# A two-layer hybrid trunk with a mixture of experts: the last round of the expert loop written out behind the loop, with a shorter last visit

## The chip, the cores and the metric

The kernel runs on one core of a Trainium2 chip. The metric is the device time of one execution in microseconds (us); the time of a kernel is the median of its runs.

## The reference, cut to what matters

Two layers, each on 128 prompt tokens and 128 sample tokens of width 1024. A layer has an attention part (three kinds of heads) and then a feed-forward part in which each token is sent to 8 of 64 experts of width 256, besides one expert that all share. All is float32, and the experts' weights (3 MB for each expert) are read from HBM once a layer.

```python
def moe_ffn(h, w_router, b_router, w_gate, w_up, w_down, ws_gate, ws_up, ws_down):
    ...
    _, eidx = lax.top_k(jnp.where(emask, sel, -jnp.inf), TOP_K)
    ...
    gates = jnp.zeros((T, N_EXPERTS), jnp.float32).at[jnp.arange(T)[:, None], eidx].set(w_sel)
    hid = jax.nn.silu(jnp.einsum('td,edf->tef', t, w_gate)) * jnp.einsum('td,edf->tef', t, w_up)
    routed = jnp.einsum('tef,efd->td', hid * gates[:, :, None].astype(hid.dtype), w_down)
    shared = (jax.nn.silu(t @ ws_gate) * (t @ ws_up)) @ ws_down
    return (routed + shared).reshape(shp)
```

## The kernel before

Every engine has its own program, written by hand, and the programs meet in counting semaphores. A layer runs its attention part, its router, and then the experts in *visits*. A visit handles two or three experts at once: their chosen tokens stand side by side in the 128 rows of one tile. The form says how the rows are split ("two": 64 and 64, "three": 64, 32 and 32, "top": 96 and 32). Seven visits stand in the code one after another (`VISITS`). The other 48 experts are handled in rounds of three visits (`ROUND`: three, three and two experts), 8 experts a round. The rounds are a loop on each engine that takes part (`Fori(FIRST_ROUND, last_round)`), from round 2 to the number of rounds that VectorE computed and that each engine loads into a register (`n_visits`). With these inputs there are six rounds in each layer, so 25 visits in a layer.

A visit `t` (`b` is its place in the round) does this on TensorE (PE), in this order:

- the gate and the up products of its experts into PSUM bank 4 (line 1010), each after a wait for the weights' DMA;
- the **gather**: rows of x are picked for the three visits ahead by products with a 0/1 matrix (`gather`, line 976). A round gathers the eight column blocks of its successor, three, two and three in a visit; ScalarE and VectorE copy them to `gathered` (lines 1255 and 1749);
- the two **transposes** of `hidden` (line 1036). `hidden` is made by ScalarE (silu, line 1270) and VectorE (line 1744), and ScalarE copies the transposed rows back to SBUF (`hiddenT`, line 1287);
- the **scatter** of the visit before (line 992): its outputs `y_hi` and `y_lo` are sent back to their tokens and summed in PSUM banks 0 to 3;
- the **scatter preparation** of the next visit (`scatter_prep`, line 984), which VectorE turns into `put` and `slot_gate` (`slots_of`, lines 1701 and 1703);
- the down product (line 1051), which ScalarE and VectorE split into `y_hi` (line 1290) and `y_lo` (line 1757).

On VectorE a visit also has the **choice** (`choose`, lines 1691 and 1694): the 0/1 matrices for a visit further on. It stands between `slots_of` and the two `y_lo`.

Behind the loop PE scatters the last visit's outputs (line 1084), and ScalarE, VectorE and GpSimd (POOL) normalise the sum and add it to x. In layer 0 this is followed by layer 1's attention part: PE modulates with `w_ada` (line 816), transposes x (line 624) and multiplies with `w_in` (line 794), whose blocks ScalarE first splits into a high part (line 1139) and VectorE into a low part (line 1334).

SyncE (SP) issues all weight loads in one queue. A load of an expert into one of four slots waits until PE has finished with that slot (`freed`). At the end of layer 0 the same queue goes on with layer 1's blocks: the first waits for the last visit but one, the third block that is loaded (`m == 4`) for the last down product.

Of the kernel before, what the change touches and what calls it, by code (L numbers as in the profile page):

```python
# [122 lines left out]
def program(nc, io):  # L123
# [143 lines left out]
    with ctx:  # L267
# [144 lines left out]
        def _(sp):  # L412
# [5 lines left out]
            for l in range(DEPTH):  # L418
# [59 lines left out]
                for a in range(SLOTS, 16, 2):  # L478
                    pair = (a, a + 1)
                    for name, by in (("w_gate", "gate_mm"), ("w_up", "gu_mm")):  # L480
                        for n in pair:
                            freed(by, user[n - SLOTS] + 1)
                            load_expert(sp, l, n, experts[n], name, user[n])
                    if a == SLOTS:
                        sp.wait_ge(table_ready, l + 1)
                        sp.wait_ge(sht_mm, l + 1)
                    if a + 2 < 16:
                        experts.update({n: expert_of(n - FIRST_FREE) for n in (a + 2, a + 3)})
                    else:
                        last_round = sp.value_load(n_visits[0:1, 0:1], min_val=LAST_ROUND, max_val=MOST)  # L490
                    for n in pair:
                        freed("down_mm", 2 * (user[n - SLOTS] + 1))
                        load_expert(sp, l, n, experts[n], "w_down", user[n])
                    if a == SLOTS:
                        sp.dma_start(shared_down_w[:, :], rows(io["ws_down"][l])).then_inc(shared_in, 16)

                with sp.Fori(FIRST_ROUND, last_round) as q:

# [118 lines left out]
        def _(pe):  # L617
# [211 lines left out]
            for l in range(DEPTH):  # L829
# [164 lines left out]

                def visit(q, b, form, ns, loads, extra=(), inside={}):

# [19 lines left out]
                    if first:  # L1016
                        pe.wait_ge(S["picked"], FIXED)
                        pe.wait_ge(table_ready, l + 1)
                    else:
                        pe.wait_ge(S["picked"], t + (AHEAD + 1))  # L1020
# [8 lines left out]
                    if not first:  # L1029
                        pe.wait_ge(S["ylo_done"], of_round(q, 6, 2 * (b + 1)))  # L1030
                    for j, bank, done in zip(GATHERED[(b + 1) % 3], (5, 6, 7), ("ga_a", "ga_d", "ga_c")):
                        gather(j, FIXED - 1 if first else 0, AHEAD, bank, 0).then_inc(S[done], 1)
                    pe.wait_ge(S["hid_done"], t + 1)
                    for j in range(FT):
# [3 lines left out]
                    if extra:  # L1038
                        pe.wait_ge(extra_ready, len(EXTRA) * l + t + 1)
                    if not first:  # L1040
                        scatter(b % 3, type(q) is int and q == 0 and b == 0)
                    pe.wait_ge(S["hidT_done"], t + 1)
                    scatter_prep((b + 2) % 3)
                    pe.wait_ge(S["xg_a"], t + 2)
                    pe.wait_ge(S["xg_d"], t + 1)
                    pe.wait_ge(S[f"dn_in{b}"], loads)
# [28 lines left out]
                pe.wait_ge(table_ready, l + 1)  # L1075
                last_round = pe.value_load(n_visits[0:1, 0:1], min_val=LAST_ROUND, max_val=MOST)
                with pe.Fori(FIRST_ROUND, last_round) as q:
                    for b, (form, ks) in ROUND.items():
                        visit(q, b, form, ks, loaded_in_round(q, b))
                for n in range(2):  # L1080
                    pe.wait_ge(S["ylo_done"], last_round * 6 + (n + 1))
                    for g in range(NG):
# [8 lines left out]
        def _(act):  # L1091
# [117 lines left out]
            for l in range(DEPTH):  # L1209
# [56 lines left out]

                def visit(q, b, extra=(), first=False):
                    t, js, a = of_round(q, 3, b + 1), GATHERED[(b + 1) % 3], FIXED - 1 if first else 0
                    act.wait_ge(S["gu_mm"], t + 1)
                    run(silu[:, :], PS[:, 4, 0:F], ACT.Silu).then_inc(S["silu_done"], 1)  # L1270
                    if extra:
# [7 lines left out]
                        last.then_inc(extra_ready, 1)  # L1279
                    act.wait_ge(S["ga_a"], t + 5)  # L1280
                    last = gathered(js[0:1], a, AHEAD, 5)
                    if len(js) == 3:
                        act.wait_ge(S["ga_c"], of_round(q, 2, {0: 2, 2: 3}[b]))
                        last = gathered(js[2:3], a, AHEAD, 7)
                    last.then_inc(S["xg_a"], 1)
                    act.wait_ge(S["ht_mm"], t + 1)
# [7 lines left out]
                act.wait_ge(table_ready, l + 1)  # L1294
                last_round = act.value_load(n_visits[0:1, 0:1], min_val=LAST_ROUND, max_val=MOST)
                with act.Fori(FIRST_ROUND, last_round) as q:
                    for b in ROUND:
                        visit(q, b)
                act.wait_ge(acc_done, NG * l + 1)
                sum_squares(4 * l + 3, lambda g: PS[:, 2 * g:2 * g + 2, :].rearrange("p a n -> p (a n)"))  # L1300
# [3 lines left out]
        def _(dve):  # L1304
# [223 lines left out]
            for l in range(DEPTH):  # L1528
# [187 lines left out]
                step(v.tensor_copy(overflow_at, PS[es, 7, 449:452]))  # L1716
                step(v.tensor_scalar(n_visits[0:1, 0:1], PS[0:1, 7, 452:453], 4.0 * LAST_ROUND + 3.0, None, ALU.add))
                settled()
# [15 lines left out]

                def visit(q, b, following, form, position, n, first=False):


                    t, a = of_round(q, 3, b + 1), FIXED - 1 if first else 0
                    if not first:
                        codes = codes_of(position, n)  # L1740
# [5 lines left out]
                    if first:  # L1746
                        codes = codes_of(position, n)
                    dve.wait_ge(S["ga_d"], t + 1)
                    v.tensor_copy(xgT[:, a:, GATHERED[slot][1], :], PS[:, 6, 0:(AHEAD - a) * P].rearrange("p (u s) -> p u s", u=AHEAD - a))\
                        .then_inc(S["xg_d"], 1)  # L1750
                    dve.wait_ge(S["put_mm"], t + 2)
                    slots_of((b + 2) % 3, following)
                    choose((b + 2) % 3, form, codes)
                    for n, bank in enumerate((6, 5)):
# [7 lines left out]
                last_round = dve.value_load(n_visits[0:1, 0:1], min_val=LAST_ROUND, max_val=MOST)  # L1762
                with dve.Fori(FIRST_ROUND, last_round) as q:
                    for b in ROUND:
                        form, ks = ROUND[(b + 1) % 3]
                        visit(q, b, form, form, q * 8 + (ks[0] + (16 if b == 2 else 8) - FIRST_FREE), len(ks))
                post_norm(4 * l + 3, lambda g: PS[:, 2 * g:2 * g + 2, :].rearrange("p a n -> p (a n)"), BCAST * 4 * (l + 1),
# [97 lines left out]
```

## Time and profile before

| | us |
|---|---|
| median of 3 runs | 1336.33 |
| range of the 3 runs | 1332.15 to 1336.51 |
| the profiled execution | 1336.02 |
| its span in the trace | 1334.2 |
| TensorE matmul busy | 1159.8 (87% of the span) |
| VectorE busy | 439.8 (33%) |
| ScalarE busy | 302.4 (23%) |

The span is the stretch that the trace covers; the time of the same execution is 1.8 us longer. The mean granted clock of TensorE was 0.96 of full speed. The weight loads moved 491 MB, and the core's 16 DMA engines were busy for 0.9 of the span.

### The profile page before, as it was taken

The page shows a single profiled execution, that of the slowest core. Times are in us where ns is not written, and L with a number is a line of the kernel's source. Part 1 is how long each engine was busy: PE and PEld are TensorE (multiplying, and loading weights), DVE is VectorE, ACT ScalarE, POOL GpSimd, SP SyncE. Part 2 cuts the span into 40 slices and gives each one's busy share as a digit, 9 for nine tenths or more (in the row PEclk, how much of TensorE's full clock was granted, in tenths as well). Part 3 has the DMA queues.
Part 4 walks back from the last instruction along what each step waited for, and adds up shares of the span by engine and source line. Part 5 has one row for each costly group of instructions (what it writes and reads, how often), then busy time and mean ns, then how long its engine had stood idle before and what let it go on. Part 6 is the DMA issues. An engine that isn't in the chain of part 4 may idle for free.

```text
span 1334.2 us, 25927 instructions
## 1 busy us (share of the span) xinstructions
PE 1159.8 (87%) x10206; PEld 726.1 (54%) x10206; DVE 439.8 (33%) x1216; ACT 302.4 (23%) x566; POOL 69.3 (5%) x85
## 2 busy tenths in 40 slices
PE   5998999999888887978899989999988888787876
PEld 4775766645454453544468776565544454453543
DVE  0645565222212212212246474622122212212213
ACT  1623542211111111111144355211111111111111
POOL 0230020000000000000033002000000000000000
PEclk9998999999898899989899999999999999999998
DMA  9789587999999999999994947689999999999994
GB/s 365 265 328 400 210 357 293 414 412 392 420 421 422 421 422 422 422 422 421 422 401 168 361 169 307 250 366 420 413 420 420 422 421 422 421 422 422 422 422 198
DMA packets 86319, 497.67 MB, mean 373 GB/s; under 512 B 7728, under 2 KB 7728, under 8 KB 36336
## 3 DMA queue, kind: packets, MB, share of 16 engines
q1 hardware_dynamic: 84416, 491.48, 90.3%
q0 software_dynamic: 1840, 5.31, 1.0%
q8 instruction: 44, 0.72, 0.2%
q14 instruction: 19, 0.16, 0.0%
HBM read 494.14 MB, written 2.62 MB: 372 GB/s over the span
## 4 chain that ended last, share of the span: by engine, by line
PE 49%; DMA 43%; ACT 2%; SPq 2%; DVE 1%; issue 1%; POOL 0%; DVEq 0%; ACTq 0%
DMA weights<-in_w_up 40%; PE PS L1010 19%; PE PS L794 11%; PE PS L1051 4%; PE PS L976 3%; PE PS L947 2%; PE PS L992 2%; PE PS L816 2%; DMA weights<-in_w_ada 2%; DMA weights<-in_w_in 2%; PE PS L969 1%; SPq L448 1%; PE PS L767 1%; PE PS L760 1%; PE PS L898 1%
## 5 line engine op out<-in xcount | busy, mean ns | idle before, releaser
L1010 PE MATMUL PS<-weights,gathered 128*32 128x256 f32 (+1 forms) x5248 | 401.8, 415 | 129.1 <-DMA weights<-in_w_up 89.4
L1010 PEld LDWEIGHTS PS<-weights,gathered 128*32 128x32 f32 (+1 forms) x5248 | 226.7, 125 | 320.4 <-DMA weights<-in_w_up 106.4
L1051 PE MATMUL PS<-weights,hiddenT 128*32 128x512 f32 (+1 forms) x1312 | 185.1, 601 | 0.9 <-issue 0.6
L1744 DVE SCALAR_TENSOR_TENSOR hidden<-PS,slot_gate,silu 128x256 f32<-128x256 f32 x50 | 24.2, 484 | 482.7 <-ACT silu L1270 482.7
L1270 ACT ACTIVATE silu<-PS 128x256 f32<-128x256 f32 x50 | 19.2, 384 | 507.6 <-PE PS L1010 507.6
L976 PE MATMUL PS<-pick_rows,x_parts 128*128 128x384 f32 (+2 forms) x640 | 119.1, 335 | 0.0
L976 PEld LDWEIGHTS PS<-pick_rows,x_parts 128*128 128x128 f32 x640 | 102.6, 188 | 21.1 <-issue 20.9
L794 PE MATMUL PS<-weights_split,hT_high 128*128 128x512 f32 x448 | 108.2, 395 | 5.2 <-ACT hT_high L1120 2.6
L1290 ACT ACTIVATE y_hi<-PS 128x512 fp32r<-128x512 f32 x100 | 59.7, 597 | 226.5 <-PE PS L1051 226.5
L1051 PEld LDWEIGHTS PS<-weights,hiddenT 128*32 128x32 f32 (+1 forms) x1312 | 50.9, 116 | 96.0 <-issue 91.2
L794 PEld LDWEIGHTS PS<-weights_split,hT_high 128*128 128x128 f32 x448 | 82.9, 188 | 26.8 <-issue 8.4
L1757 DVE TENSOR_TENSOR y_lo<-PS,y_hi 128x512 fp32r<-128x512 f32 x100 | 69.2, 692 | 81.2 <-ACT y_hi L1290 81.2
L1334 DVE TENSOR_TENSOR weights_split<-weights,weights_split 128x4096 fp32r<-128x4096 f32 x14 | 63.3, 4544 | 19.6 <-ACT weights_split L1139 19.6
L545 POOL TENSOR_SCALAR rstd<-sum_squares 128x1 f32<-128x1 f32 x16 | 10.9, 679 | 1085.0 <-ACT h L1153 1074.2
L992 PE MATMUL PS<-y_hi,put 128*128 128x512 f32 x192 | 63.7, 413 | 0.0
L992 PE MATMUL PS<-y_lo,put 128*128 128x512 f32 x192 | 59.4, 391 | 0.0
L1701 DVE CAST put<-PS 128x256 fp32r<-128x256 f32 x52 | 22.1, 424 | 107.7 <-PE PS L984 107.7
L1255 ACT ACTIVATE gathered<-PS 128x384 f32<-128x384 f32 (+2 forms) x92 | 44.8, 492 | 54.2 <-PE PS L976 54.0
L794 PE MATMUL PS<-weights_split,hT_low 128*128 128x512 f32 x224 | 54.5, 395 | 0.0
L816 PE MATMUL PS<-weights,c_columns 128*32 128x256 f32 x768 | 46.6, 394 | 7.4 <-DMA weights<-in_w_ada 7.4
L1139 ACT ACTIVATE weights_split<-weights 128x4096 fp32r<-128x4096 f32 (+1 forms) x14 | 49.1, 3510 | 10.6 <-DMA weights<-in_w_in 10.5
L794 PEld LDWEIGHTS PS<-weights_split,hT_low 128*128 128x128 f32 x224 | 42.2, 189 | 9.8
(273 smaller groups left out, 956.6 us busy)
## 6 DMA issues: line engine op xcount, KB each, us to landing
weights<-in_w_gate SPq DMA_DIRECT2D x128, 1024.0 KB, 13.3
weights<-in_w_up SPq DMA_DIRECT2D x128, 1024.0 KB, 15.3
weights<-in_w_down SPq DMA_DIRECT2D x128, 1024.0 KB, 15.3
weights<-in_w_ada SPq DMA_DIRECT2D x24, 2048.0 KB, 13.7
weights<-in_w_in SPq DMA_DIRECT2D x9, 2048.0 KB, 11.2
weights<-in_w_out SPq DMA_DIRECT2D x4, 2048.0 KB, 16.0
weights<-in_w_in SPq DMA_DIRECT2D x2, 1024.0 KB, 24.3
weights<-in_ws_gate SPq DMA_DIRECT2D x2, 1024.0 KB, 4.8
```

What stands on the lines that cost most here:

```text
L794: last = mm(PS[:, banks[g], :], rows_[:, j, g, :], w[:, j * HALF:(j + 1) * HALF], start=start and j == 0, stop=w is lo and j == KT - 1, sk ...
L816: last = mm(PS[32 * q:32 * q + 32, bank, 0:QUARTER], cb[:, jj, :, :].rearrange("p g c -> p (g c)"), w[:, j, q * QUARTER:(q + 1) * QUARTER] ...
L947: last = mm(PS[:, 2 + g, :].rearrange("p (a n) -> p a n", a=2), hT[:, j, g, :], wsg[:, :, j, :], start=j == 0, stop=j == KT - 1, skip_grou ...
L976: last = mm(PS[:, bank, at:at + (z - a) * P].rearrange("p (u s) -> p u s", u=z - a), x2[:, g, part, j, :], pickr[:, a:z, g, :], start=(g, ...
L992: mm(PS[:, 2 * g + n, :], put[:, u, g * T:(g + 1) * T], y[:, n * HALF:(n + 1) * HALF], start=first and part == 0, stop=False, skip_group_c ...
L1010: last = mm(PS[a:z, 4, half * F:(half + 1) * F], xgT[:, (b + 1) % 3, j, a:z], w[e][:, half, j, :], start=j == 0, stop=j == KT - 1, tile_po ...
L1051: last = mm(PS[a:z, bank, :], hidT[:, j, a:z], w[e][:, j, n * HALF:(n + 1) * HALF], start=j == 0, stop=j == FT - 1, tile_position=(0, a), ...
L1139: run(hi, w, ACT.Copy).then_inc(w_high, 1)
L1255: return run(xgT[:, a:z, js[0]:js[-1] + 1, :], PS[:, bank, 0:len(js) * n].rearrange("p (j u s) -> p u j s", j=len(js), u=z - a), ACT.Copy)
L1290: run(yhi[:, n * HALF:(n + 1) * HALF], PS[:, bank, :], ACT.Copy).then_inc(S["yhi_done"], 1)
L1334: v.tensor_tensor(lo, w, hi.bitcast(f32), ALU.subtract).then_inc(w_low, 1)
L1757: v.tensor_tensor(ylo[:, cols], PS[:, bank, :], yhi[:, cols].bitcast(f32), ALU.subtract).then_inc(S["ylo_done"], 1)
```

## The change

The loops of PE, ScalarE and VectorE now end one round earlier (`at_end` is the old end less one), and the last round stands behind each loop as code of its own, with the register `at_end` in the place of the loop's counter. SP keeps its loop over all rounds. The last visit of that last round is marked `final`. In it PE has no gather and no scatter preparation, ScalarE and VectorE have no copies of gathered rows, VectorE has no `slots_of` and no `choose`, and the waits that belonged to them are gone. The scatter of the visit before stands ahead of the transposes instead of behind them.

```diff
@@ SyncE
-                        last_round = sp.value_load(n_visits[0:1, 0:1], min_val=LAST_ROUND, max_val=MOST)
+                        at_end = sp.value_load(n_visits[0:1, 0:1], min_val=LAST_ROUND - 1, max_val=MOST - 1)
...
+                last_round = sp.snap(at_end + 1)
                 with sp.Fori(FIRST_ROUND, last_round) as q:
@@ TensorE, visit
-                    for j, bank, done in zip(GATHERED[(b + 1) % 3], (5, 6, 7), ("ga_a", "ga_d", "ga_c")):
+                    for j, bank, done in () if final else zip(GATHERED[(b + 1) % 3], (5, 6, 7), ("ga_a", "ga_d", "ga_c")):
                         gather(j, FIXED - 1 if first else 0, AHEAD, bank, 0).then_inc(S[done], 1)
+                    if final:
+                        scatter(b % 3, False)
                     pe.wait_ge(S["hid_done"], t + 1)
...
-                    if not first:
+                    if not first and not final:
                         scatter(b % 3, type(q) is int and q == 0 and b == 0)
                     pe.wait_ge(S["hidT_done"], t + 1)
-                    scatter_prep((b + 2) % 3)
-                    pe.wait_ge(S["xg_a"], t + 2)
-                    pe.wait_ge(S["xg_d"], t + 1)
+                    if not final:
+                        scatter_prep((b + 2) % 3)
+                        pe.wait_ge(S["xg_a"], t + 2)
+                        pe.wait_ge(S["xg_d"], t + 1)
@@ TensorE, behind the visits
-                last_round = pe.value_load(n_visits[0:1, 0:1], min_val=LAST_ROUND, max_val=MOST)
-                with pe.Fori(FIRST_ROUND, last_round) as q:
+                at_end = pe.value_load(n_visits[0:1, 0:1], min_val=LAST_ROUND - 1, max_val=MOST - 1)
+                with pe.Fori(FIRST_ROUND, at_end) as q:
                     for b, (form, ks) in ROUND.items():
                         visit(q, b, form, ks, loaded_in_round(q, b))
+                for b, (form, ks) in ROUND.items():
+                    visit(at_end, b, form, ks, loaded_in_round(at_end, b), final=b == 2)
                 for n in range(2):
-                    pe.wait_ge(S["ylo_done"], last_round * 6 + (n + 1))
+                    pe.wait_ge(S["ylo_done"], at_end * 6 + (n + 7))
@@ ScalarE
+                    if not final:
+                        act.wait_ge(S["ga_a"], t + 5)
+                        last = gathered(js[0:1], a, AHEAD, 5)
...
+                with act.Fori(FIRST_ROUND, at_end) as q:
                     for b in ROUND:
                         visit(q, b)
+                for b in ROUND:
+                    visit(at_end, b, final=b == 2)
@@ VectorE
+                    if not final:
+                        dve.wait_ge(S["ga_d"], t + 1)
...
+                        dve.wait_ge(S["put_mm"], t + 2)
+                        slots_of((b + 2) % 3, following)
+                        choose((b + 2) % 3, form, codes)
...
+                with dve.Fori(FIRST_ROUND, at_end) as q:
                     for b in ROUND:
-                        form, ks = ROUND[(b + 1) % 3]
-                        visit(q, b, form, form, q * 8 + (ks[0] + (16 if b == 2 else 8) - FIRST_FREE), len(ks))
+                        visit_in_round(q, b)
+                for b in ROUND:
+                    visit_in_round(at_end, b, b == 2)
```

This is what stands on TensorE in the last visit of layer 1 before, from the end of the up product to the end of the loop. The names are those of the semaphores and buffers above; `pick_rows,x_parts` is the gather, `const,hidden` the transposes, `y_hi,put` and `y_lo,put` the scatter, `pick` the scatter preparation.

```order
L1010 MATMUL PS<-weights,gathered 64x256 x15
L976 MATMUL PS<-pick_rows,x_parts 128x384 [waits ylo_done_1]
L976 MATMUL PS<-pick_rows,x_parts 128x384 x11
L1036 MATMUL PS<-const,hidden 128x128 [waits hid_done_1]
L1036 MATMUL PS<-const,hidden 128x128
L992 MATMUL PS<-y_hi,put 128x512 x2
L992 MATMUL PS<-y_lo,put 128x512 x2
L992 MATMUL PS<-y_hi,put 128x512 x2
L984 MATMUL PS<-pick 128x137 [waits hidT_done_1]
L1051 MATMUL PS<-weights,hiddenT 64x512 [waits dn_in2_1,xg_d_1,xg_a_1]
L1051 MATMUL PS<-weights,hiddenT 64x512 x7
L1077 COMPARE_AND_BRANCH
```

And the same place now (line 1011 is the up product, 993 the scatter, 1039 the transposes, 1055 the down product, 1090 the scatter behind the last visit):

```order
L1011 MATMUL PS<-weights,gathered 64x256 x15
L1031 REGISTER_ALU
L993 MATMUL PS<-y_hi,put 128x512 [waits ylo_done_1]
L993 MATMUL PS<-y_hi,put 128x512
L993 MATMUL PS<-y_lo,put 128x512 x2
L993 MATMUL PS<-y_hi,put 128x512 x2
L1039 MATMUL PS<-const,hidden 128x128 [waits hid_done_1]
L1039 MATMUL PS<-const,hidden 128x128
L1055 MATMUL PS<-weights,hiddenT 64x512 [waits dn_in2_1,hidT_done_1]
L1055 MATMUL PS<-weights,hiddenT 64x512 x7
L1090 MATMUL PS<-y_hi,put 128x512 [waits ylo_done_1]
```

Twelve gather products and two preparation products are gone, the eight scatter products stand directly behind the up product, and nothing stands any longer between the transposes and the down product, which itself waits for `hidT_done`.

On ScalarE the last visit before reads:

```order
L1270 ACTIVATE silu<-PS 128x256 [waits gu_mm_1]
L1280 REGISTER_ALU
L1255 ACTIVATE gathered<-PS 128x3x128 [waits ga_a_1]
L1283 REGISTER_ALU
L1255 ACTIVATE gathered<-PS 128x3x128 [waits ga_c_1]
L1287 ACTIVATE hiddenT<-PS 128x256 [waits ht_mm_1]
L1289 REGISTER_ALU
```

and now:

```order
L1275 REGISTER_ALU
L1276 ACTIVATE silu<-PS 128x256 [waits gu_mm_1]
L1294 ACTIVATE hiddenT<-PS 128x256 [waits ht_mm_1]
L1296 REGISTER_ALU
L1297 ACTIVATE y_hi<-PS 128x512 [waits down_mm_1]
```

The two copies of gathered rows between the silu and the copy of the transposed rows are gone.

## Rows read from the trace of the kernel before

**Rows 1.** The page: its head.
```profile
span 1334.2 us, 25927 instructions
```

**Rows 2.** The chain that ended last, in order of time: start us, us, what.
```profile
1297.34 13.51 DMA weights<-in_w_up
...
1314.57 2.32 PE PS L976 x12
```

**Rows 3.** Timeline, last visit of layer 1: start us, us, engine, line, operation.
```profile
1314.50 2.06 PEld L976 LDWEIGHTS PS<-pick_rows,x_parts 128*128 128x128 f32 x12 [0.39 <-issue]
...
1315.03 0.48 DVE L1744 SCALAR_TENSOR_TENSOR hidden<-PS,slot_gate,silu 128x256 f32<-128x256 f32 x1 [8.98 <-ACT silu L1270]
...
1316.55 0.38 PEld L1036 LDWEIGHTS PS<-const,hidden 128*128 128x128 f32 x2
...
1316.84 0.31 PEld L992 LDWEIGHTS PS<-y_hi,put 128*128 128x128 f32 x2
...
1318.81 0.12 PEld L984 LDWEIGHTS PS<-pick 128*128 128x128 bf16 x2 [0.27 <-issue]
...
1319.03 3.65 PE L1051 MATMUL PS<-weights,hiddenT 128*64 128x512 f32 x16
```

**Rows 4.** Timeline, the visit before it, with two gathered blocks.
```profile
1298.42 0.37 PEld L1036 LDWEIGHTS PS<-const,hidden 128*128 128x128 f32 x2
...
1299.02 0.38 ACT L1287 ACTIVATE hiddenT<-PS 128x256 f32<-128x256 f32 x1 [0.43 <-PE PS L1036]
```

**Rows 5.** Timeline, first visit of layer 1; last row: window, busy, PEclk, DMA.
```profile
862.55 0.32 PEld L1036 LDWEIGHTS PS<-const,hidden 128*128 128x128 f32 x2 [0.86 <-DVE hidden L1744]
...
863.10 0.38 ACT L1287 ACTIVATE hiddenT<-PS 128x256 f32<-128x256 f32 x1 [0.95 <-PE PS L1036]
863.59 0.14 PEld L984 LDWEIGHTS PS<-pick 128*128 128x128 bf16 x2 [0.73 <-issue]
...
864.22 6.52 PE L1051 MATMUL PS<-weights,hiddenT 128*64 128x512 f32 x16 [0.21 <-issue]
...
864.00:865.00 1.00, 0.79 (x3) 0.33 (x4) 0.95 (x6) 0.00 (x0) 0.00 (x0) 0.50 1.02 410
```

**Rows 6.** The chain at the end of layer 0 and behind it.
```profile
674.21 2.31 PE PS L976 x12
...
693.84 1.09 PE PS L624 x8
```

**Rows 7.** Line 454, issues from 668 to 669 us: durations ns, start us, landing.
```profile
L454 SPq DMA_DIRECT2D weights<-in_w_ada x1: 499/499/499, 668.1 to 668.1; - x1
L454 SPq DMA_DIRECT2D weights<-in_w_in x1: 3719/3719/3719, 668.6 to 668.6; - x1
...
DMA to landing us min/median/max: 17.6/20.1/22.5
```

**Rows 8.** Timeline behind layer 0's last visit.
```profile
684.84 3.66 PE L816 MATMUL PS<-weights,c_columns 128*32 128x256 f32 x64
...
690.80 0.66 PE L775 MATMUL PS<-const,mod_raw 128*128 128x128 f32 x4 [0.38 <-DVE x L1405]
...
691.84 3.61 ACT L1139 ACTIVATE weights_split<-weights 128x4096 fp32r<-128x4096 f32 x1
...
697.23 0.63 ACT L1120 ACTIVATE hT_high<-hT_full 128x512 fp32r<-128x512 f32 x1
...
699.33 4.03 PE L794 MATMUL PS<-weights_split,hT_high 128*128 128x512 f32 x16
```

**Rows 9.** Visits without and in the loop (timeline), instruction fetches, a small load.
```profile
954.87 7.09 PE L1010 MATMUL PS<-weights,gathered 128*32 128x256 f32 x128
...
1025.34 3.66 PE L1010 MATMUL PS<-weights,gathered 128*32 128x256 f32 x64 [0.95 <-DMA weights<-in_w_gate]
...
q8 instruction: 44, 0.72, 0.2%
...
cache_dk<-in_cache_diff_k POOLq DMA_DIRECT2D x2, 256.0 KB, 6.3
```

More of the change, by code:

```diff
@@ L993, in scatter, with visit @@
                                    start=first and part == 0, stop=False, skip_group_check=True)
-                def visit(q, b, form, ns, loads, extra=(), inside={}):
+                def visit(q, b, form, ns, loads, extra=(), inside={}, final=False):
                     t, tiles, first = of_round(q, 3, b + 1), TILES[form], q == -1 if type(q) is int else False
@@ L1018, in visit @@
                         pe.wait_ge(table_ready, l + 1)
-                    else:
+                    elif not final:
                         pe.wait_ge(S["picked"], t + (AHEAD + 1))
@@ L1265, in _, with visit @@
                 run(shT[:, :, :, :], PS[:, 2, :].rearrange("p (g j t) -> p g j t", g=NG, j=FT), ACT.Copy).then_inc(shT_ready, 1)
-                def visit(q, b, extra=(), first=False):
+                def visit(q, b, extra=(), first=False, final=False):
                     t, js, a = of_round(q, 3, b + 1), GATHERED[(b + 1) % 3], FIXED - 1 if first else 0
@@ L1279, in visit @@
                         last.then_inc(extra_ready, 1)
[L1280 to L1285, printed above, removed]
+                    if not final:
+                        act.wait_ge(S["ga_a"], t + 5)
+                        last = gathered(js[0:1], a, AHEAD, 5)
+                        if len(js) == 3:
+                            act.wait_ge(S["ga_c"], of_round(q, 2, {0: 2, 2: 3}[b]))
+                            last = gathered(js[2:3], a, AHEAD, 7)
+                        last.then_inc(S["xg_a"], 1)
                     act.wait_ge(S["ht_mm"], t + 1)
@@ L1294, in _ @@
                 act.wait_ge(table_ready, l + 1)
-                last_round = act.value_load(n_visits[0:1, 0:1], min_val=LAST_ROUND, max_val=MOST)
-                with act.Fori(FIRST_ROUND, last_round) as q:
+                at_end = act.value_load(n_visits[0:1, 0:1], min_val=LAST_ROUND - 1, max_val=MOST - 1)
+                with act.Fori(FIRST_ROUND, at_end) as q:
                     for b in ROUND:
                         visit(q, b)
+                for b in ROUND:
+                    visit(at_end, b, final=b == 2)
                 act.wait_ge(acc_done, NG * l + 1)
@@ L1716, in _ @@
                 step(v.tensor_copy(overflow_at, PS[es, 7, 449:452]))
-                step(v.tensor_scalar(n_visits[0:1, 0:1], PS[0:1, 7, 452:453], 4.0 * LAST_ROUND + 3.0, None, ALU.add))
+                step(v.tensor_scalar(n_visits[0:1, 0:1], PS[0:1, 7, 452:453], 4.0 * (LAST_ROUND - 1) + 3.0, None, ALU.add))
                 settled()
@@ L1733, in _, with visit @@
                     choose(t % 3, form, codes_of(ns[0] - FIRST_FREE, len(ns)))
-                def visit(q, b, following, form, position, n, first=False):
+                def visit(q, b, following, form, position, n, first=False, final=False):
                     t, a = of_round(q, 3, b + 1), FIXED - 1 if first else 0
-                    if not first:
+                    if not first and not final:
                         codes = codes_of(position, n)
@@ L1747, in visit @@
                         codes = codes_of(position, n)
[L1748 to L1753, printed above, removed]
+                    if not final:
+                        dve.wait_ge(S["ga_d"], t + 1)
+                        v.tensor_copy(xgT[:, a:, GATHERED[slot][1], :], PS[:, 6, 0:(AHEAD - a) * P].rearrange("p (u s) -> p u s", u=AHEAD - a))\
+                            .then_inc(S["xg_d"], 1)
+                        dve.wait_ge(S["put_mm"], t + 2)
+                        slots_of((b + 2) % 3, following)
+                        choose((b + 2) % 3, form, codes)
                     for n, bank in enumerate((6, 5)):
@@ L1761, in _, with visit_in_round @@
                     visit(*round_of(t), visit_of(t + 1)[0], form, ns[0] - FIRST_FREE, len(ns), t == 0)
-                last_round = dve.value_load(n_visits[0:1, 0:1], min_val=LAST_ROUND, max_val=MOST)
-                with dve.Fori(FIRST_ROUND, last_round) as q:
+                at_end = dve.value_load(n_visits[0:1, 0:1], min_val=LAST_ROUND - 1, max_val=MOST - 1)
+                def visit_in_round(q, b, final=False):
+                    form, ks = ROUND[(b + 1) % 3]
+                    visit(q, b, form, form, q * 8 + (ks[0] + (16 if b == 2 else 8) - FIRST_FREE), len(ks), final=final)
+                with dve.Fori(FIRST_ROUND, at_end) as q:
                     for b in ROUND:
-                        form, ks = ROUND[(b + 1) % 3]
-                        visit(q, b, form, form, q * 8 + (ks[0] + (16 if b == 2 else 8) - FIRST_FREE), len(ks))
+                        visit_in_round(q, b)
+                for b in ROUND:
+                    visit_in_round(at_end, b, b == 2)
                 post_norm(4 * l + 3, lambda g: PS[:, 2 * g:2 * g + 2, :].rearrange("p a n -> p (a n)"), BCAST * 4 * (l + 1),
```

## The prediction, made before the changed kernel ran

> **What bounds the kernel now.** I read the chain that ended last first, in order of time, because the change touches only one round in each layer. In the middle of the expert phase each step of that chain is a load of expert weights, and PE only waits for it. The last such load lands at 1310.85, where its row ends [rows 2]: 1297.34 + 13.51. Behind it nothing is loaded any more, and the chain runs over PE: up product, gather 2.32, transposes, scatter, preparation, down product (3.65 from 1319.03 [rows 3]), and then the last scatter and the norm. So a microsecond taken from PE in the last visit is one taken from the end. The same link, gather 2.31 at 674.21, stands on the chain at the end of layer 0 [rows 6], and the chain goes on over PE into layer 1 (693.84). The reader is to see that the two last visits are on the path, and that the other 48 visits, or at least those that wait for weights, are not.
>
> **The first two visits of the written-out round** do the same work as before. PE waits for weights in them; in the round boundary of the loop that I show, it stood 0.95 us until the gate weights landed [rows 9]. I cost them at nothing. What hides them is that wait; if it were gone, a longer visit would count in full.
>
> **The last visit, step by step** (layer 1's numbers). Before, PE's weight loads begin the gather at 1314.50, the transposes at 1316.55, the scatter at 1316.84, the preparation at 1318.81, and the down product starts at 1319.03 [rows 3].
> - The gather takes 1316.55 − 1314.50 = 2.05 of PE's stream, transposes 0.29, scatter 1318.81 − 1316.84 = 1.97, preparation 0.22. Together 4.53.
> - Now the scatter starts at 1314.50 and ends at 1316.47. `hidden` is ready at 1315.03 + 0.48 = 1315.51, so its wait costs nothing; the scatter covers it with 0.96 to spare.
> - The transposes start at 1316.47. From their first weight load to ScalarE's copy I take the visit before, where ScalarE had just one copy of gathered rows and was free: 1299.02 − 1298.42 = 0.60, and the copy takes 0.38 [rows 4]. From the copy's end to PE's next instruction: 863.59 − (863.10 + 0.38) = 0.11 [rows 5], the one place where PE really stood for this copy.
> - The down product starts at 1316.47 + 0.60 + 0.38 + 0.11 = 1317.56, against 1319.03. **The gain is 1.47 us**, not the 2.27 of the work removed: 0.8 goes into a new wait of PE for `hiddenT`, which the scatter used to cover.
>
> Bounds for this term: the whole way from transposes to the next PE instruction was 1.04 in the first visit [rows 5] instead of my 1.09, which gives 1.52; if the transposes take what they took in the last visit before ScalarE started (0.16 more, since ScalarE was busy with a gathered copy until then), 1.31. I take 1.47, since the two copies are gone. A gain above 2.27 is excluded, since no more work is taken out.
>
> What is queued behind the new wait is the down product alone, and for that `y_hi`, `y_lo` and the last scatter, all on the path and all already shifted. The work taken from ScalarE and VectorE stood off the path: VectorE's choice ended before the first `y_lo` had to start, so it gives nothing. No DMA is removed or moved. SP's loop is the same; its wait of the third block of layer 1 for the last down product is met 1.47 earlier, but the queue is full then.
>
> **Does layer 0's gain reach the end?** What follows there needs loads that were issued long before and come out of a full queue, so they won't land earlier. The second half of `w_ada` lands at 668.1 + 17.6 = 685.7, and `w_in`'s first block at 668.6 + 22.5 = 691.1 [rows 7].
> - PE's modulation starts at 684.84 and needs the second half after half of its 3.66, at 686.67 [rows 8]. Shifted by 1.47 it needs it at 685.20, and waits 0.5. Behind it PE stood 0.38 until 690.80 for line 775, so PE reaches it about 0.1 late; it stands idle again behind it, before the transposes of line 624.
> - ScalarE's split starts at 691.84 [rows 8]. Shifted it would start at 690.37 and must wait until 691.1, so it moves by only 0.7. PE first needs its results at 699.33; the high rows of the first group come out of ScalarE at 697.23 + 0.63 = 697.86 [rows 8]. That leaves 1.47 of reserve, and 0.8 of it is used.
> So all of the 1.47 should pass. If the split gates it instead, only 691.84 − 691.1 = 0.7 passes. From there, every load of layer 1 waits for PE until the expert phase, so it shifts with PE, and the saturated stream then starts 1.47 earlier.
>
> **Sum:** 2 × 1.47 = 2.94. The profiled execution took 1336.02, of which 1334.2 is span [rows 1]; 1336.02 − 2.94 = 1333.08. The median of the three runs is 0.3 above the profiled one, so 1333.1 to 1333.4; I say **1333.2**. That is 0.22% less, under the 0.5% that a measurement of this kernel can tell from no change (its three runs alone lie 4.4 apart).
>
> **Rivals.**
> 1. *Layer 0's gain is swallowed* by the loads that don't move. For it: 685.7 and 691.1 both fall inside the shifted need. Against it: reserve of a few tenths remains behind each. It gives 1336.3 − 1.47 − 0 to 0.7 = 1334.1 to 1334.9.
> 2. *The clock of TensorE falls in the new wait.* In layer 1's first visit PE stood 0.86 for `hidden` and then for `hiddenT`, the granted clock went to 0.50 (1.2 GHz), and 16 down products took 6.52 instead of 3.65 [rows 3, 5]. In the changed last visit there is one wait of 0.8 instead of two, behind 2 us of dense scatter. If it happened in both layers, 2 × 2.87 = 5.7 is lost against 2.94: 1339.1, slower by 0.2%. In one layer: 1336.2. The Trainium skill, TensorE: Matmul & The Clock Gate, section "What's actually happening", has a clock gate that follows how busy PE has been of late, and so speaks against every new idle stretch; the first visit's row agrees with it, while the last visit here has less idle time around it.
> 3. *The other side: the code behind the loop isn't there when PE reaches it.* The written-out round is fetched from memory while the weight stream fills the DMA engines. The trace has 44 fetches of 0.72 MB together, so 16 KB each, and a small load in a busy stretch took 6.3 from issue to landing [rows 9]. If one such fetch stood open in the last visit on PE in both layers, behind the last weights, 2 × 6.3 = 12.6 is lost: 1333.4 + 12.6 = 1346, slower by 0.7%. It turns the gain into a loss from a stall of 1.5 a layer, and into more than 0.5% from 4.8. Against it: the seven visits ahead of the loop are such straight code too, and there 128 products run in 7.09 without a gap while DMA is full [rows 9].
> 4. *A loop turn less is worth something.* If the branch back to the loop's start cost PE a stall, one of six would be gone. The gap there is 0.95 and ended with the weights' landing [rows 9], so it is worth at most 0.95 a layer if it were on the path: 1331.4. In the trace it isn't. The Trainium skill, Runtime: NRT & Kernel Launch, section "Instruction fetch mechanics", says that a taken branch out of the fetched window stalls for the target's fetch, and that straight code is fetched ahead; by that page the change can only gain here, and the trace bears out its second half.
> 5. *The change does nothing*, because PE's order in the last visit doesn't set its end (a DMA of `w_down` landing late would). But the down product starts 0.22 behind the preparation's first weight load [rows 3], so such a wait had no room: 1336.3.
>
> **Chances.** As forecast 0.58, layer 0 swallowed 0.20, clock 0.07 (mostly one layer), code fetch 0.06, loop turn 0.04, nothing 0.03, other 0.02. Only the fetch gives slower by over 0.5%; faster by over 0.5% needs 6.7 and could come only from the spread of runs. So faster 0.03, same 0.91, slower 0.06. The range holds the first two cases, the one-layer clock case and the runs' own spread (the lowest run before less 2.94 is 1329.2; a median seldom lies so low): 1330.0 to 1337.0.
>
> **What would show it.** In the changed trace: the down product of the last visit starts 3.06 behind the scatter's first weight load, in both layers (1.47 less than now); PE stands 0.7 to 0.8 for `hiddenT`; its clock is 1.00 there; VectorE has only `hidden` and two `y_lo` in that visit. Behind layer 0 the first product with `w_in` starts 1.47 earlier, counted from the landing of the last up weights, and ScalarE's split only 0.7 earlier. The last up weights of layer 1 land about 1.5 earlier than 1310.9, which is layer 0's gain passed on. I'm wrong if that landing doesn't move, if down products take over 5 us, or if PE has a gap in the last round that ends with nothing the profile names.

## The result: 0.2 to 0.5% less, more than forecast

The changed kernel takes 1329.33 us (median of 13 runs, 1327.49 to 1332.17), the kernel before 1333.89 beside it (13 runs, 1329.61 to 1339.88). The ratio is 0.9961, with a 95% interval of 0.9947 to 0.9975: between 3.3 and 7.1 us less. The forecast was 1333.2 in a range of 1330.0 to 1337.0, so the time lies below the range, and the 2.94 less that stood behind it is below this interval.

The profiled execution of the changed kernel took 1328.08 us. First its page: the head, the busy times and the fetches.

```profile
span 1326.3 us, 25777 instructions
PE 1164.4 (88%) x10178; PEld 725.9 (55%) x10178; DVE 434.3 (33%) x1188; ACT 301.1 (23%) x562; POOL 69.3 (5%) x85
...
q8 instruction: 51, 0.84, 0.3%
```

The span is 7.9 us shorter [rows 1], more than the medians differ (4.56). The 7.9 must not be divided among the edits before it is known how much two traces of one kernel differ (the first experiment). The chain that ended last, at the end of layer 1:

```profile
1293.84 10.79 DMA weights<-in_w_up
...
1304.67 3.67 PE PS L1011 x32
1308.34 2.05 PE PS L993 x8
1310.39 0.24 PE PS L1039 x2
...
1310.65 0.39 ACT hiddenT L1294
...
1311.09 3.68 PE PS L1055 x16
```

The gather (2.32 in [rows 2]) has left the chain, and ScalarE's copy of the transposed rows has come onto it. The same place in the timeline, against [rows 3]:

```profile
1308.27 0.30 PEld L993 LDWEIGHTS PS<-y_hi,put 128*128 128x128 f32 x2 [0.39 <-issue]
...
1308.81 0.48 DVE L1753 SCALAR_TENSOR_TENSOR hidden<-PS,slot_gate,silu 128x256 f32<-128x256 f32 x1 [6.42 <-ACT silu L1276]
...
1310.00 0.43 PEld L1039 LDWEIGHTS PS<-const,hidden 128*128 128x128 f32 x2
...
1310.65 0.38 ACT L1294 ACTIVATE hiddenT<-PS 128x256 f32<-128x256 f32 x1 [1.88 <-PE PS L1039]
1311.09 3.65 PE L1055 MATMUL PS<-weights,hiddenT 128*64 128x512 f32 x16 [0.47 <-ACT hiddenT L1294]
```

From the first weight load behind the up product to the down product it is 1311.09 − 1308.27 = 2.82, and 4.53 before. I call this the distance of a last visit. The granted clock stayed at 1.00 (2.4 GHz) over the new wait (columns: window, busy of PE, PEld, DVE, ACT, POOL, PEclk, DMA share, GB/s):

```profile
1308.00:1311.00 3.00, 2.62 (x14) 1.81 (x10) 0.48 (x1) 0.73 (x2) 0.00 (x0) 1.00 0.11 46
```

Behind layer 0's last visit, against [rows 8]:

```profile
683.99 1.93 PE L817 MATMUL PS<-weights,c_columns 128*32 128x256 f32 x32 [0.66 <-DMA weights<-in_w_ada]
...
689.31 3.62 ACT L1145 ACTIVATE weights_split<-weights 128x4096 fp32r<-128x4096 f32 x1 [0.83 <-DMA weights<-in_w_in]
...
695.89 4.08 PE L795 MATMUL PS<-weights_split,hT_high 128*128 128x512 f32 x16
```

Both waits that the prediction worked out are there: PE for the second half of `w_ada` (0.66, forecast 0.5), ScalarE for the first block of `w_in` (0.83). The last up weights of layer 1 landed at 1293.84 + 10.79 = 1304.63, against 1310.85 before: 6.2 earlier, where 1.5 was forecast. And a place that the prediction did not look at, layer 1's first visit, on VectorE and PE:

```profile
857.10 0.30 DVE L1700 TENSOR_TENSOR pick<-const,slot_of 128x128 bf16<-128x128 f32 x1 [2.15 <-issue]
...
858.79 0.50 PE L1039 MATMUL PS<-const,hidden 128*128 128x128 f32 x2 [0.35 <-DVE hidden L1753]
...
860.49 3.65 PE L1055 MATMUL PS<-weights,hiddenT 128*64 128x512 f32 x16 [0.34 <-issue]
```

Here the down product took 3.65, and 6.52 before with the clock at 0.50 [rows 5]; and PE stood 0.35 for `hidden`. In the trace of before the same two engines read:

```profile
860.85 0.30 DVE L1691 TENSOR_TENSOR pick<-const,slot_of 128x128 bf16<-128x128 f32 x1 [2.52 <-issue]
...
862.55 0.51 PE L1036 MATMUL PS<-const,hidden 128*128 128x128 f32 x2 [0.72 <-DVE hidden L1744]
```

VectorE's stop ahead of the first choice, which ends with nothing that the profile names, was 2.52 and is 2.15; PE's wait for `hidden` shrank with it. Is that chance, or the change?

### The profile page after: what moved, and what is told of

It is laid out like the page before. It is cut to its first block, busy times and chain, and to the rows that moved or that the text cites. A ratio compares the mean times of both kernels' runs of the same rounds, so it can differ in the third digit from the quotient of the medians.

```text
span 1326.3 us, 25777 instructions
## 1 busy us (share of the span) xinstructions
PE 1164.4 (88%) x10178; PEld 725.9 (55%) x10178; DVE 434.3 (33%) x1188; ACT 301.1 (23%) x562; POOL 69.3 (5%) x85
## 4 chain that ended last, share of the span: by engine, by line
PE 53%; DMA 39%; ACT 2%; SPq 2%; DVE 1%; issue 1%; POOL 0%; DVEq 0%; ACTq 0%
DMA weights<-in_w_up 36%; PE PS L1011 22%; PE PS L795 11%; PE PS L1055 5%; PE PS L977 3%; PE PS L993 2%; PE PS L948 2%; PE PS L817 2%; DMA weights<-in_w_ada 2%; DMA weights<-in_w_in 2%; PE PS L970 1%; SPq L448 1%; PE PS L768 1%; PE PS L761 1%; PE PS L899 1%
## 5 line engine op out<-in xcount | busy, mean ns | idle before, releaser
L1011 PE MATMUL PS<-weights,gathered 128*32 128x256 f32 (+1 forms) x5248 | 414.3, 427 | 116.4 <-DMA weights<-in_w_up 87.9
L1011 PEld LDWEIGHTS PS<-weights,gathered 128*32 128x32 f32 (+1 forms) x5248 | 231.7, 128 | 314.7 <-DMA weights<-in_w_up 104.7
L1055 PE MATMUL PS<-weights,hiddenT 128*32 128x512 f32 (+1 forms) x1312 | 182.3, 596 | 1.7 <-ACT hiddenT L1294 0.9
L977 PE MATMUL PS<-pick_rows,x_parts 128*128 128x384 f32 (+2 forms) x616 | 114.3, 335 | 0.0
L977 PEld LDWEIGHTS PS<-pick_rows,x_parts 128*128 128x128 f32 x616 | 98.6, 188 | 20.3 <-issue 20.1
```

Of the source, the lines that this page charges most:

```text
L977: last = mm(PS[:, bank, at:at + (z - a) * P].rearrange("p (u s) -> p u s", u=z - a), x2[:, g, part, j, :], pickr[:, a:z, g, :], start=(g, ...
L1011: last = mm(PS[a:z, 4, half * F:(half + 1) * F], xgT[:, (b + 1) % 3, j, a:z], w[e][:, half, j, :], start=j == 0, stop=j == KT - 1, tile_po ...
L1055: last = mm(PS[a:z, bank, :], hidT[:, j, a:z], w[e][:, j, n * HALF:(n + 1) * HALF], start=j == 0, stop=j == FT - 1, tile_position=(0, a), ...
```

## The experiments

Eleven runs were made: eight new kernels, the kernel before once more and the changed kernel twice more. Theory A: the change is worth what its two last visits lose (1.7 us each, 3.4 in all), and the rest is spread. Theory B: the whole measured difference of 5.2 us comes from the change, a good part of it at another place. Differences in time are ratios times the 1334 us of before, where no medians are named.

**The kernel before against itself, and the changed kernel again.** No edit.

> The kernel before itself, timed against itself. Theory A (the two last visits gain 1.7 us each, the rest of the measured gain is spread of the runs and of TensorE's clock): ratio 1.000 with an interval of about 0.002 on either side, and in this second trace the stretch of layer 1 between its first product with w_in and the first wait for loop weights, 277.9 us before, is shorter if the first visit's down product runs at full clock (3.65 instead of 6.52). Theory B (the change gains about 1.8 us more somewhere else): ratio 1.000 as well, and the fall of the clock in layer 1's first visit is there again.

> The changed kernel once more, for a second interval and a second trace. Theory A: 3.4 us less than before, ratio 0.9975, with 1.7 us in each last visit. Theory B: 5.2 us less, ratio 0.996.

Measured: before against itself 0.9993 (0.998 to 1.0005). Changed: 0.9969 (0.9955 to 0.9984), 2.1 to 6.0 us less, which holds both theories. The copy's trace has the 2.52 again, and the clock fell again in layer 1's first visit; the changed kernel's second trace has 2.16, and a fall:

```profile
862.26 0.29 DVE L1691 TENSOR_TENSOR pick<-const,slot_of 128x128 bf16<-128x128 f32 x1 [2.52 <-issue]
...
865.63 5.35 PE L1051 MATMUL PS<-weights,hiddenT 128*64 128x512 f32 x16 [0.32 <-issue]
```

```profile
856.56 0.30 DVE L1700 TENSOR_TENSOR pick<-const,slot_of 128x128 bf16<-128x128 f32 x1 [2.16 <-issue]
...
859.93 5.02 PE L1055 MATMUL PS<-weights,hiddenT 128*64 128x512 f32 x16 [0.21 <-issue]
```

So the stop of VectorE goes with the kernel, and the fall of the clock does not: it comes with either. This sets how far two spans can be compared: the fall there cost 0 to 2.9 us.

**Only the written-out round.** Edit, on each of the three engines:

```diff
-                    visit(at_end, b, form, ks, loaded_in_round(at_end, b), final=b == 2)
+                    visit(at_end, b, form, ks, loaded_in_round(at_end, b), final=False)
```

> The last round is written out behind the loops, but its last visit is a full one as in the loop. Theory A: nothing, ratio 1.000, down product 4.53 us behind the first weight load that follows the up product. Theory B (leaving the loop one round earlier is itself worth something): ratio 0.9986, 1.8 us less. Theory C (fetches of code behind the loop stall): slower.

Measured: 0.9992 (0.9979 to 1.0004), no change that can be told; the 1.8 us less of theory B (0.9986) lie inside the interval too. The distance is 4.52, as before. VectorE's stop is 2.15 here too, though nothing of the work has changed: it goes with the written-out code, not with the short visit. But a second stop comes, so that `hidden` gains less (PE waited 0.62 for it):

```profile
859.69 0.29 DVE L1700 TENSOR_TENSOR pick<-const,slot_of 128x128 bf16<-128x128 f32 x1 [2.15 <-issue]
...
860.77 0.23 DVE L1700 TENSOR_TENSOR pick<-const,slot_of 128x64 bf16<-128x64 f32 x1 [0.17 <-issue]
```

Theory C falls: in no trace has PE, ScalarE or VectorE an idle stretch of over 0.1 us in the last round that the profile puts down to nothing. Nor did the loop turn that is saved give anything: PE's wait for the gate weights at the start of the last round is 0.91 to 0.98 in both layers of all 13 traces, with and without the loop.

**Without the move of the scatter.** The last visit stays short, but its scatter stands behind the transposes:

```diff
-                    if final:
-                        scatter(b % 3, False)
                     pe.wait_ge(S["hid_done"], t + 1)
...
-                    if not first and not final:
+                    if not first:
```

> The last visit without gather, preparation and choice, but with its scatter behind the transposes as in the other visits. The transposes then wait for hidden (ready about 1.0 us after the up product), the scatter's 1.73 us come behind them and cover the copy of the transposed rows. Theory A: the down product starts about 1.05 + 0.43 + 1.73 = 3.2 us behind the end of the up product instead of 2.82, so the move of the scatter is worth 0.4 us a layer, 0.8 in all; ratio to before 0.998. Theory B: 0.9966.

Measured: 0.9967 (0.9951 to 0.9984), an interval that holds the 0.998 expected under theory A, and 0.9966. The timing can't tell this kernel from the changed one, the trace can:

```profile
1306.48 3.67 PE L1011 MATMUL PS<-weights,gathered 128*64 128x256 f32 x32 [1.04 <-DMA weights<-in_w_up]
...
1311.25 0.48 PE L1037 MATMUL PS<-const,hidden 128*128 128x128 f32 x2 [1.10 <-DVE hidden L1751]
...
1313.49 3.65 PE L1053 MATMUL PS<-weights,hiddenT 128*64 128x512 f32 x16
```

From the last up product's start to the down product it is 7.01, against 6.42 in the changed kernel and 8.14 before. So leaving work out is worth 1.13 in a last visit, and the move 0.59, more than the 0.4 expected.

**The move alone.** Gather, preparation, copies and choice stay, the scatter goes ahead of the transposes:

```diff
-                    for j, bank, done in () if final else zip(GATHERED[(b + 1) % 3], (5, 6, 7), ("ga_a", "ga_d", "ga_c")):
+                    for j, bank, done in zip(GATHERED[(b + 1) % 3], (5, 6, 7), ("ga_a", "ga_d", "ga_c")):
...
-                    if not final:
-                        scatter_prep((b + 2) % 3)
+                    scatter_prep((b + 2) % 3)
```

> The last visit keeps its gather, preparation, copies and choice; only its scatter stands ahead of the transposes. Theory A (a scatter that no longer covers the copy of the transposed rows costs PE a wait of about 0.7): the down product starts 2.05 (gather) + 1.73 (scatter) + 0.65 + 0.38 + 0.06 + 0.22 = 5.1 us behind the first weight load after the up product, against 4.52 before, so 0.6 us more a layer, ratio 1.001. If the move were good by itself, under 4.52.

Measured: 1.0012 (0.9997 to 1.0027). The distance is 5.16, against 4.53: PE stands for ScalarE's copy of the transposed rows, which the scatter used to cover. The move is good only where the gather is gone, since it is `hidden` that the scatter then covers.

```profile
1310.01 2.06 PEld L977 LDWEIGHTS PS<-pick_rows,x_parts 128*128 128x128 f32 x12 [0.39 <-issue]
...
1314.95 0.29 PE L985 MATMUL PS<-pick 128*128 128x137 bf16 x2 [0.48 <-ACT hiddenT L1293]
1315.17 0.20 PEld L1054 LDWEIGHTS PS<-weights,hiddenT 128*64 128x64 f32 x4
```

**Layer 1 alone.** Edit: `final=b == 2 and l == 1` on each engine.

> The short last visit in layer 1 alone; layer 0 ends with a full one. Theory A: the wait between up and down product is 4.52 in layer 0 and 2.82 in layer 1, so half the gain: 1.7 us less than before, ratio 0.9987. Theory B (more is gained elsewhere, by what comes with the short visit of layer 0): the median falls by more than 3 us less than the full change's, or this alone gives 3 us and more.

Measured: 0.9982 (0.9968 to 0.9997), 0.4 to 4.3 us less: half the gain lies in it, and so does more. From up to down product it is 8.10 in layer 0, 6.42 in layer 1.

**The scatter cut in two.** The new third argument of `scatter` says which of its eight products are issued; five go ahead of the transposes, three behind them. Edit:

```diff
                     if final:
-                        scatter(b % 3, False)
+                        scatter(b % 3, False, range(5))
...
+                    if final:
+                        scatter(b % 3, False, range(5, 8))
+                    elif not first:
```

> The changed kernel, but the last visit's scatter is cut: five of its eight products ahead of the transposes, three behind them. hidden is ready 1.02 us after the first scatter weight load, five products take 1.08, and the last three and the copy of the transposed rows then run side by side. Theory A: the down product starts 1.08 + 0.65 + 0.38 + 0.06 = 2.2 us behind the first weight load instead of 2.82, so 0.6 us a layer less than the changed kernel, ratio to before 0.9965. Rival: ScalarE or PE's in-order queue adds the same wait elsewhere, 2.8.

Measured: 0.9973 (0.9956 to 0.9989), where 0.9965 was expected. The last visit's distance is near the 2.2 expected: 2.30 instead of 2.82, in both layers.

```profile
1310.50 0.30 PEld L994 LDWEIGHTS PS<-y_hi,put 128*128 128x128 f32 x2 [0.38 <-issue]
...
1312.80 3.65 PE L1058 MATMUL PS<-weights,hiddenT 128*64 128x512 f32 x16
```

But layer 0's part did not arrive behind the loads of layer 1 (column A of the table below). ScalarE stood 1.93 for `w_in`, and PE for ScalarE:

```profile
696.00 2.08 PE L795 MATMUL PS<-weights_split,hT_high 128*128 128x512 f32 x8 [0.36 <-ACT hT_high L1129]
698.34 2.11 PE L795 MATMUL PS<-weights_split,hT_high 128*128 128x512 f32 x8 [0.26 <-ACT hT_high L1129]
```

**Two products that keep PE busy in the first visit**, on the changed kernel, on the kernel before, and with the cut scatter. `busy(1, 1)` is one product into bank 1, which no one reads at that time; in the trace of the changed kernel with them the two took 0.65 and 0.60 us:

```diff
+                    if first:
+                        busy(1, 1)
                     pe.wait_ge(S["hid_done"], t + 1)
...
+                    if first:
+                        busy(1, 1)
                     pe.wait_ge(S["hidT_done"], t + 1)
```

> The changed kernel with two extra products on an unused bank in each layer's first visit, one ahead of the wait for hidden and one ahead of the wait for the transposed rows. Theory A (the spread between traces is the granted clock that falls in these waits, at random): the first visits' down products take 3.65 in both layers, and the median is up to 1.5 us under the changed kernel's. Rival (the fall has another cause): the down product still takes 5.0 to 6.5 in one of them.

> The kernel before, with the two extra products in each layer's first visit and nothing else changed. If falls of the clock in layer 1's first visit are what before has beyond the tails (1.7 to 2.9 us in three traces of kernels that stand 0.62 to 0.72 for hidden there): down products of 3.65 in both first visits and 1 to 2 us less, ratio 0.9985 to 0.9992. If the clock falls are no more frequent than in the changed kernel, or the fall has another cause: ratio 1.000.

> The changed kernel with both additions, the cut scatter (0.55 a layer by its trace) and the two products in the first visits. If they add up: 1.1 us below fill_first, ratio to before 0.9952 to 0.996, under the changed kernel. Rival: the cut scatter's gain in layer 0 is swallowed by loads that do not move, then only 0.5 us.

> The changed kernel on the chip of the next two, as their base. Theory A (two tails of 1.7, 0.4 in layer 1's first visit, and fewer falls of the clock there): ratio 0.997, and the gap on VectorE ahead of layer 1's first choice is 2.15 again. Theory B (5.2 us are real throughout): 0.996.

Measured: changed with products 0.996 (0.9945 to 0.9974), before with products 0.9988 (0.9973 to 1.0002), cut scatter with products 0.997 (0.9957 to 0.9983), changed kernel 0.9985 (0.9969 to 1.0001): this third measurement of the changed kernel doesn't exclude that nothing was gained, and 0.997 was expected of it. On the kernel before the products gave 1.9 us less by the medians, as expected, but no change is inside the interval too. In all three traces with the products the down product took 3.65 in both layers' first visits; the kernel before with them:

```profile
861.87 0.51 PE L1038 MATMUL PS<-const,hidden 128*128 128x128 f32 x2 [0.23 <-DVE hidden L1748]
...
863.56 3.65 PE L1055 MATMUL PS<-weights,hiddenT 128*64 128x512 f32 x16 [0.41 <-issue]
```

The cut scatter with products was expected at 0.9952 to 0.996 and missed it. It has the shortest span of all, 1325.1, and beside the changed kernel on the same chip a median of 1328.88 against 1331.25. The gain over the changed kernel is 2.4 in these medians, but their two intervals overlap, so that is not settled. Against the changed kernel with products its trace gains 0.52 in layer 1 and 0.03 in layer 0 (columns D and A): of the two that is the rival, in which the late loads swallow layer 0's part. The third run of the changed kernel had the longest wait of ScalarE:

```profile
690.62 3.62 ACT L1145 ACTIVATE weights_split<-weights 128x4096 fp32r<-128x4096 f32 x1 [2.02 <-DMA weights<-in_w_in]
```

**All traces beside each other.** U is the start of layer 0's last up product, from the start of the span. A to D are differences of two starts in a trace's timeline: A from the last up product of layer 0 to the transposes of the cache behind the first three blocks of `w_in`; B from there to the down product of layer 1's first visit; C from there to the next gather (10.49 where the clock stayed up, the rest is the fall); D from layer 1's last up product to its down product.

| kernel | ScalarE's wait for `w_in` | U | A | B | C | D |
|---|---|---|---|---|---|---|
| before | 0 | 670.54 | 73.20 | 120.49 | 13.36 | 8.14 |
| before, copy | 0 | 671.89 | 73.24 | 120.51 | 12.19 | 8.11 |
| round only | 0 | 669.05 | 73.23 | 121.12 | 12.19 | 8.12 |
| layer 1 alone | 0.40 | 669.35 | 73.19 | 120.73 | 11.72 | 6.42 |
| move alone | 0 | 667.98 | 73.81 | 120.44 | 10.49 | 8.76 |
| before, products | 0 | 669.85 | 73.24 | 120.47 | 10.49 | 8.12 |
| changed | 0.83 | 668.75 | 71.65 | 120.09 | 10.49 | 6.42 |
| changed, again | 0.95 | 668.01 | 71.78 | 120.14 | 11.86 | 6.43 |
| changed, third | 2.02 | 668.89 | 72.82 | 120.13 | 10.49 | 6.42 |
| order kept | 0.24 | 668.34 | 72.13 | 120.08 | 10.49 | 7.01 |
| cut scatter | 1.93 | 668.71 | 72.18 | 120.12 | 11.99 | 5.90 |
| changed, products | 1.47 | 666.55 | 72.30 | 120.10 | 10.49 | 6.43 |
| cut, products | 2.00 | 666.45 | 72.27 | 120.11 | 10.49 | 5.90 |

From the end of stretch C to layer 1's last up product the traces scatter between 433.3 and 435.4 with no order by kernel, so no gain shows there. The 7.9 us between the first two spans are then 1.8 in U, 1.55 in A, 0.4 in B, 2.9 in C and 1.7 in D, less 0.4 in that stretch.

U stands ahead of every short visit. Yet its three values for kernels with the loop over all rounds (669.9 to 671.9) all lie above the ten with the written-out round (666.5 to 669.4). Of the 2.5 us between the two means 1.5 stand ahead of the first visit's down product, in work in which the kernels with and without the written-out round do not differ. Whether that is chance or comes with where the code lies is open; no theory here explains it, and the time of round only (up to 2.8 us less) doesn't exclude it.

## Why the prediction was wrong, step by step

1. **What bounds it: right.** D falls by what PE's last visit loses, and so does A where the loads are there. The first two visits of the written-out round cost and gave nothing that a trace shows in them or that the timing can tell (round only: 0.9992, 0.9979 to 1.0004).
2. **The gain of a last visit: 1.47 forecast, 1.70 measured** (8.12 to 6.42). The failing term is the scatter's 1.97, taken from its first weight load to the preparation's. That stretch held PE's stop of 0.27 ahead of the preparation, which stands in the preparation's row [rows 3] and belongs to its own wait. The scatter took 1310.00 − 1308.27 = 1.73. The rest held: transposes to ScalarE 0.65 (0.60 forecast), copy 0.38, to PE 0.06 (0.11). The new wait was there, but with 0.47 of idle PE instead of 0.7 to 0.8.
3. **"So all of the 1.47 should pass": wrong in part.** The reserve was reckoned from one landing of `w_in`. Of the 1.7 of layer 0, A kept 1.57, 1.44 and 0.40 in the three traces of the changed kernel. By the table, what is lost is ScalarE's wait less some 0.75: 0.83 loses 0.1, 2.02 loses 1.3, and in the cut scatter 1.93 loses 1.2. ScalarE's reserve is used up first, as the prediction put it, but it is about 0.75 and not the 1.47 of the prediction, and the landing varies by more than was left. The 1.47 was read against the first group of `w_in` products alone. The high rows of the second group come later, in the trace of before at 699.64 + 0.66 = 700.30:

```profile
699.64 0.66 ACT L1120 ACTIVATE hT_high<-hT_full 128x512 fp32r<-128x512 f32 x1
```

   PE takes them up at about 701.35 (an estimate: 699.33 and half of 4.03 [rows 8]), which leaves 1.05; where the other 0.3 goes is not traced. In the cut scatter PE stood for both groups, 0.36 and 0.26. So my first rival is not a rival but the tail of the same case.
4. **What the sum left out: layer 1's first visit.** B is 0.38 shorter in all seven traces with the short visit in layer 0 (mean 120.11) than in the three of the loop kernel (120.49), since VectorE's stop is 2.15 for 2.52. In the loop kernel the sequencer stands 0.40 behind the last of three register loads in that stop, and 0.03 in every trace with the written-out round. In the three kernels with the written-out round and a full visit in layer 0 the second stop of 0.17 takes most of it back: PE's wait for `hidden` is 0.61 to 0.63 there, against 0.72 in the loop kernel and 0.35 to 0.37 in the changed one. What round only and layer 1 alone have more in B than move alone (0.7 and 0.3) arises earlier, in the attention part. So this gain goes with code that stands elsewhere and not with the visit's own work; what in the code sets the stop stays open, as no run varied it by itself.

   And the clock falls there in some executions: in four of five traces with a full last visit in layer 0 and no added products (mean 1.5 lost), in two of five with a short one (mean 0.6). That a shorter wait for `hidden` makes falls rarer is not shown: in layer 0's first visit PE stood 0.58 to 0.60 for it in all ten, and the clock fell in one (the copy, down product 5.11). With the two products there was no fall in three of three; by the four in ten without a fall, chance alone would give that once in sixteen, so it speaks for the remedy and is no proof.
5. **The base: the largest part of the miss.** 1333.2 stood on three runs with a median of 1336.33. Later, before had medians of 1333.89, 1334.71, 1333.84 and 1334.03 in 13 to 30 runs. Of the 3.9 us between forecast and time some 2.3 are the base (1333.2 + 2.94 = 1336.14 against 1333.89), the other 1.6 the gain. The prediction saw the 4.4 between its runs, and its own arithmetic named 1329.2, but it let the range end at 1330.0.

The sum with what the traces show: 1.7 in layer 1, 0.4 to 1.6 in layer 0, 0.4 in the first visit, and about 0.9 if falls are as much rarer as in these ten traces: 3.4 to 4.6, of which the 0.9 is not shown. The three measurements of the changed kernel gave 4.56, 4.30 and 2.78 less by their medians. The times alone do not decide: theory A's 3.4 lies in all three intervals; theory B's 5.2 lies in the first (3.3 to 7.1) and the second (2.1 to 6.0) and outside the third (−0.1 to 4.1). What the change gives, and where, is read from the distances.

Of the other rivals: the clock did not fall in the new wait (1.00 in the window, and it stayed up in the last visit of both layers in all 13 traces). The Trainium skill, TensorE: Matmul & The Clock Gate, section "What's actually happening", ties the clock to how busy PE was of late; here one wait behind 1.7 us of dense scatter left it alone, while two waits in a row in layer 1's first visit let it fall in six of ten traces. The code fetches grew from 44 to 51, and no stall of code shows. A loop turn less gave nothing: the wait for weights at that place is as long as before.

## What to carry to other kernels

Work that is taken from between two dependent steps is worth what it took less what it covered: look for the wait behind it first, then move what is left so that it covers the longest remaining latency, and cut it if it can cover two. A gain at the end of one stage arrives in the next only as far as loads that were issued long before are in time; one trace gives one landing, and it varied by a microsecond here. Where a difference is a few tenths of a per cent, compare distances inside the traces rather than spans, and take the base from many runs.

## What the runs showed that I had not expected

- A stop of VectorE ahead of its first `choose` in layer 1, where it loads registers from a table, changed from 2.52 to 2.15 with code that stands elsewhere, and a second stop of 0.17 came in three kernels (round only, move alone, layer 1 alone). In layer 0 the same stop was 2.38 to 2.40 in every kernel.
- TensorE's granted clock fell in layer 1's first visit in six of ten traces, at a cost of 1.2 to 2.9 us, although no wait of PE there is over 0.8 us (0.72, 0.56 and 0.21 in the trace of before). With two products of some 0.6 us on an unused bank it fell in none of three.
